# A mixer block of chunked recurrence: triangular systems of 16 head-chunks in one wave instead of two

## The diff under test

The whole set of 16 systems goes through one wave. Each is split in two 64x64 diagonal blocks, one on the upper and one on the lower 64 rows and columns of the array, which are inverted in place in five steps after the first (`corrections`, then `merged`); the off-diagonal corner is formed once at the end. In all 544 products of 64x64 blocks (32 in the first step, 160 corrections, 320 merges, 32 for the corners) stand in place of 272 of 128x128. The pairs of head tiles alternate. The scan takes all 8 heads in each step, with eight output-projection halves between, and each chunk's group norm follows its own scan step. GpSimd keeps two memsets; its row scaling, decay differences and scaled products go to VectorE, the shifted row's weighting goes to ScalarE (`lerp`), and the level masks become constants applied at the eviction. Some lines of the core, with indentation shortened:

```diff
+    half = np.arange(P // 2)
+    for k in range(6):
+        pair = (half[:, None] >> (k + 1)) == (half[None] >> (k + 1))
+        lower = pair & (((half[:, None] >> k) & 1) == 1) & (((half[None] >> k) & 1) == 0)
+        unit = half[:, None] == half[None]
+        put(f"step{k}" if k else "first", np.tile(unit | (lower if k else lower.T), (2, 1)))
...
+    lk = ((AA, KK), (K2, KK))
+    products(0, lk, lk_mm)
+    products(2, lk, lk_mm)
...
+    def tiles(p):
+        one, two = PAIRS[p]
+        for first_rows, second_rows in ((TOP, BOTTOM), (BOTTOM, TOP)):
+            for m in range(4):
+                yield one, m, first_rows
+                yield two, m, second_rows
+    def corrections(k, p):
+        for i, f in enumerate(PAIRS[p]):
+            if k == 1:
+                pe.wait_ge(x1_ev, 2 * p + i + 1)
+                pe.wait_ge(mm_ev, 4 * p + 2 * i + 2)
+            else:
+                pe.wait_ge(xy_ev, 4 * (k - 2) + 2 * p + i + 1)
+        for f, m, rows in tiles(p):
+            ms = slice(64 * m, 64 * m + 64)
+            last = mm(PS[2 * f][rows, ms], ULK[rows, f, m // 2, m % 2, rows], XY[rows, f, ms])
+        last.then_inc(t_mm, 1)
+    def merged(k, p):
+        pe.wait_ge(t_ev, 4 * (k - 1) + 2 * p + 2)
+        for f, m, rows in tiles(p):
+            ms, ys = slice(64 * m, 64 * m + 64), slice(T + 64 * m, T + 64 * m + 64)
+            mm(PS[2 * f + 1][rows, ms], XY[rows, f, ys], TP[rows, f, ms])
+        for f, m, rows in tiles(p):
+            ms, ys = slice(64 * m, 64 * m + 64), slice(T + 64 * m, T + 64 * m + 64)
+            last = mm(PS[2 * f + 1][rows, ys], TP[rows, f, ms], XY[rows, f, ys])
+        last.then_inc(xy_mm, 1)
+    for p in range(2):
+        for i in range(2):
+            first(2 * p + i)
+        for i in range(2):
+            outward(2 * p + i)
+        corrections(1, p)
+    for k in range(1, 6):
+        if k > 1:
+            for p in range(2):
+                corrections(k, p)
+        for p in range(2):
+            merged(k, p)
...
+    pe.wait_ge(xy_ev, 20)
+    for f in range(NF):
+        for m in range(4):
+            ms = slice(64 * m, 64 * m + 64)
+            last = mm(PS[4 + 2 * (f // 2)][BOTTOM, (f % 2) * T + 64 * m:(f % 2) * T + 64 * m + 64],
+                      ULK[TOP, f, m // 2, m % 2, BOTTOM], XY[TOP, f, ms])
+        if f % 2:
+            last.then_inc(t6_mm, 1)
+    pe.wait_ge(yf_ev, 4)
+    for f in range(NF):
+        if f % 2 == 0:
+            pe.wait_ge(t6_ev, f // 2 + 1)
+        for m in range(4):
+            ms = slice(64 * m, 64 * m + 64)
+            last = mm(PS[1 + 2 * (f // 2)][TOP, (f % 2) * T + 64 * m:(f % 2) * T + 64 * m + 64],
+                      TP[BOTTOM, f, ms], yf(f, m)[BOTTOM, BOTTOM])
+        if f % 2:
+            last.then_inc(y12_mm, 1)
...
+    residual(0)
+    fill_in()
+    solved(0)
+    fill_in()
+    states()
+    outputs(0)
+    fill_in()
+    residual(1)
+    mean(0)
+    fill_in()
+    solved(1)
+    variance(0)
+    fill_in()
+    outputs(1)
+    deviations(0)
+    fill_in()
+    mean(1)
+    fill_in()
+    variance(1)
+    fill_in()
+    deviations(1)
+    for c in range(4):
+        pe.wait_ge(yt_ready, 4 + 1)
+        if c < 3:
+            b_half(B_WOUT + 4 + c, 0, XT[:, c, :], 0)
         else:
...
+            b_banks(B_WOUT + 4 + c, XT[:, c, :], 0, 2)
+    for c in range(4):
+        pe.wait_ge(yt_ready, 4 + 2)
+        if c < 3:
+            b_half(B_WOUT + 4 + c, 0, XT[:, c, :], 1)
+        else:
+            b_banks(B_WOUT + 4 + c, XT[:, c, :], 1, 1).then_inc(unit_used, 1)
...
+    def lerp(k):
+        mu = vec("mu_tail") if k == 1 else vec("mu_shift", WIN_COLS[k] // P)
+        act.wait_ge(w_scaled, k + 1)
+        if k >= 2:
+            act.wait_ge(w_mix, k - 1)
+        act.activation(WDF[:, k % 2, :], WRAW[:, k % 2, 0:T], ACT.Copy, scale=mu).then_inc(w_lerp, 1)
...
+    for k in range(1, 6):
+        for p in range(2):
+            for i, f in enumerate(PAIRS[p]):
+                act.wait_ge(xy_mm, 2 * (k - 1) + p + 1)
+                if k < 5:
+                    act.activation(XY[:, f, :], PS[2 * f + 1][:, :], ACT.Copy).then_inc(xy_ev, 1)
+                else:
+                    act.activation(YZ[f // 2][TOP, 4 * (f % 2):4 * (f % 2) + 4, TOP],
+                                   four(PS[2 * f + 1][TOP, T:2 * T]), ACT.Copy)
+                    act.activation(XY[TOP, f, 0:T], PS[2 * f + 1][TOP, 0:T], ACT.Copy).then_inc(xy_ev, 1)
...
-        now, before = WRAW[:, k % 2, 1:T + 1], WRAW[:, k % 2, 0:T]
-        dve.wait_ge(w_scaled, k + 1)
-        dve.tensor_tensor(WDF[:, k % 2, :], before, now, sub).then_inc(own_dve, own.next())
...
-        dve.scalar_tensor_tensor(dst, WDF[:, k % 2, :], mu, now, mul, add).then_inc(w_mix, 1)
...
+        dst = PP[:, i - 14, PAD:] if i >= 14 else WRAW[:, i % 2, 1:T + 1]
+        if 2 <= i < 14:
+            dve.wait_ge(w_mix, i - 1)
+        dve.tensor_tensor(dst, PS[W_BANKS[i % 4]][:, 0:T], WLOW[:, i % 2, :], add).then_inc(w_sum, 1)
+        dve.wait_ge(w_sum, i + 1)
+        dve.tensor_tensor(dst, dst, RRB_MIX, mul).then_inc(w_scaled, 1)
...
+        if i == 15:
+            dve.scalar_tensor_tensor(KK, KK, -1.0, EC, mul, mul).then_inc(own_dve, own.next())
+        if i == 16:
+            dve.tensor_tensor(PR, PR, CC, mul).then_inc(own_dve, own.next())
...
+    def strict(n):
+        f = F_ORDER[n]
+        dve.wait_ge(lk_mm, n + 1)
+        for hh in range(2):
+            dve.tensor_tensor(ULK[:, f, hh, :, :], four(PS[2 * f + hh][:, :]), bc(con("lt"), 4),
+                              mul).then_inc(own_dve, own.next())
         dve.wait_ge(own_dve, own.n)
...
+    def corrected(k, p):
+        for f in PAIRS[p]:
+            dve.wait_ge(t_mm, 2 * (k - 1) + p + 1)
+            dve.tensor_tensor(four(TP[:, f, :]), four(PS[2 * f][:, 0:T]), bc(con(f"step{k}"), 4),
+                              mul).then_inc(t_ev, 1)
...
+    for k in range(2, 6):
+        for p in range(2):
+            corrected(k, p)
+            if k < 4:
+                window_sum(2 * (k - 2) + p)
+            if k == 2:
+                causal(p)
+            elif k == 3:
+                causal(2 + p)
+            elif k == 4:
+                window_mean(2 * p)
+                window_mean(2 * p + 1)
+        if k == 2:
...
-for k in range(13):
-    scale_rows(k)
-pool.wait_ge(k2_ready, 1)
-pool.tensor_tensor(EC, CC, SW, ALU.subtract).then_inc(ec_ready, 1)
...
-scale_rows(13)
...
-for wv in range(2):
...
-            pool.tensor_tensor(M["LEV"].rearrange("p (h c) s -> p h c s", h=2), M["LT"][:, :, 0:2, :],
-                               mask.broadcast_to([P, 2, 2, P]), ALU.mult).then_inc(levmask, 1)
+pool.wait_ge(mm_mm, 4)
+for g in range(2):
+    pool.memset(YZ[g][BOTTOM, :, TOP], 0.0).then_inc(yf_zero, 1)
```

More of the change, by code:

```diff
@@ L73 @@
 _at = 0
-for _name, _n in [("ident", P), ("eps", 1), ("eps_block", 1), ("eps_group", 1), ("swap32", P), ("swap64", P), ("blk", P), ("lt", P), ("gt", P), ("le", P),
-                  ("lev0t", P), ("lev0", P)] + [(f"lev{k}t", P) for k in range(1, 7)] + \
+for _name, _n in [("ident", P), ("eps", 1), ("eps_block", 1), ("eps_group", 1), ("swap32", P), ("swap64", P), ("blk", P), ("lt", P), ("le", P),
+                  ("first", P // 2)] + [(f"step{k}", P // 2) for k in range(1, 6)] + \
                  [("prev", P), ("diag", P), ("invc", 4 * PAD), ("freq", 1), ("sign", 1),
@@ L182, in build, with yf @@
         KTOK = ar(1024 * 3 + 512, RW)
-        RB = ar(1024 * 8, 4, T)
         SQ = IP
         YO = PV
-        GV = EC
+        GV = ar(1024 * 9, NF, P)
         MB = 12 * 1024
[L190 to L194, removed]
+        ULK = ar(MB, 32 * P).rearrange("p (f h m s) -> p f h m s", f=NF, h=2, m=4)
+        MM = ar(MB + 4096, 32 * P).rearrange("p (f h m s) -> p f h m s", f=NF, h=2, m=4)
+        TP = ar(1024 * 2, NF, T)
+        XY = ar(1024 * 8, NF, 2 * T)
+        YZ = [ar(1024 * (4 + 3 * g), 8, P) for g in range(2)]
+        RU = [ar(1024 * (8 + 2 * c), 2, 4 * P) for c in range(NT)]
+        def yf(f, m):
+            return YZ[f // 2][:, 4 * (f % 2) + m, :]
         MX = ar(MB + 512 * 6, NF, T)
@@ L501, in b_unit, with b_banks, b_last @@
                     b_half(n, dn, act, tt, start)
-            def b_last(n, act):
+            def b_banks(n, act, tt, quarters):
                 pe.wait_ge(lo_ready, n + 1)
                 s = n % RING
[L507 to L518, removed]
+                hi = act[:, tt * P:(tt + 1) * P]
+                lo = act[:, T + tt * P:T + (tt + 1) * P]
+                for h in range(2):
+                    ws = slice(512 * h, 512 * h + 512)
+                    bank = PS[2 * tt + h]
+                    mm(bank[:, :], hi, whi[:, s, ws], start=False, stop=False)
+                    mm(bank[:, :], hi, wlo[:, s, ws], start=False, stop=False)
+                    last = mm(bank[:, :], lo, whi[:, s, ws], start=False, stop=True)
+                    if h < quarters:
+                        last.then_inc(quarter_used, 1)
```

(248 more changed lines are left out.)

451 lines of the change are left out of this document (85 added, 366 removed).

## The computation

```python
p = h @ w_in; p_rw = p_rw + (token_shift(p_rw) - p_rw) * mu_shift
def step(state, inp):
    r_t, w_t, k_t, v_t, kk_t, a_t = inp
    sa = jnp.einsum('bhvk,bhk->bhv', state, -kk_t)
    state = (state * w_t[:, :, None, :] + sa[..., None] * (kk_t * a_t)[:, :, None, :]
             + v_t[..., None] * k_t[:, :, None, :])
    return state, jnp.einsum('bhvk,bhk->bhv', state, r_t)
_, y = lax.scan(step, state0, (r, w, k, v, kk, a))
y = group_norm(y) * ln_w + ln_b + bonus          # per head
y_rw = y * g
y_pool = window_means_minus_p(p_pool) @ w_pool * pool_scale
x = x + concat([y_rw, y_pool]) @ w_out
```

## Baseline

| what | us |
|---|---|
| median of 3 runs (range) | 1085.55 (1084.66 to 1090.0) |
| the profiled execution, its span | 1083.81, 1081.8 |
| TensorE busy, VectorE busy, ScalarE busy, GpSimd busy | 1004.6, 716.7, 536.7, 81.3 |
| input projection, from about 216 to 297 | 81 |
| wave 1: products and first masks, then inversion 301.6 to 348.3 | 46.7 |
| wave 1: scan to 368.2 | 20 |
| wave 2: inversion 369.5 to 413.1 | 43.6 |
| wave 2: scan to 433.3 | 20 |
| group norm, rest of the output projection, to 452 | 19 |

### Profiler output for the unedited kernel

One profiled execution on the slowest core, in us unless ns is written; L12 is line 12 of the kernel. 1 busy time (PEld: TensorE's weight loads), 2 busy tenths in 40 slices (PEclk: granted clock), 3 DMA queues, 4 the chain that ended last, 5 costly groups with the idle time before them and its releaser, 6 DMA issues.

```text
span 1081.8 us, 16537 instructions
## 1 busy us (share of the span) xinstructions
PE 1004.6 (93%) x5578; PEld 851.1 (79%) x5578; DVE 716.7 (66%) x1138; ACT 536.7 (50%) x966; POOL 81.3 (8%) x93
## 2 busy tenths in 40 slices
PE   6999999978689899899999998899889999999997
PEld 5888888856488797688888887788778787888885
DVE  4776666566978463677666768578745546766664
ACT  5655555556322021465555556464665536555542
POOL 3002000021333140000000000000210000000000
PEclk9999999989889899999999999899899999999999
DMA  7777666353210010266666664645204435666661
GB/s 199 220 234 219 183 196 188 95 141 94 91 50 17 1 40 1 78 193 198 198 187 189 200 183 137 175 133 162 96 28 136 149 98 156 204 184 194 192 184 71
DMA packets 204893, 153.94 MB, mean 142 GB/s; under 512 B 5947, under 2 KB 190624, under 8 KB 204848
## 3 DMA queue, kind: packets, MB, share of 16 engines
q1 hardware_dynamic: 203760, 151.35, 46.7%
q0 software_dynamic: 1088, 2.00, 0.7%
HBM read 152.28 MB, written 1.05 MB: 142 GB/s over the span
## 4 chain that ended last, share of the span: by engine, by line
PE 77%; DVE 11%; ACT 5%; issue 3%; DMA 2%; SPq 0%; POOL 0%; DVEq 0%; ACTq 0%; POOLq 0%
PE ps L463 76%; DVE wlo L1419 3%; DMA raw<-in_w_ckv 1%; ACT whi L1027 1%; DVE XT L1464 1%; ACT XT L1063 1%; ACT arena L1048 1%; DMA raw<-in_ffn_w_gate 1%; PE ps L533 1%; DVE arena L1696 0%; DVE arena L1704 0%; DVE X L1438 0%; DVE arena L1556 0%; DMA raw<-in_w_down 0%; DVE arena L1554 0%
## 5 line engine op out<-in xcount | busy, mean ns | idle before, releaser
L463 PE MATMUL ps<-XT,whi 128*128 128x512 f32 x1440 | 524.5, 406 | 8.0 <-DVE XT L1464 6.6
L1419 DVE TENSOR_TENSOR wlo<-raw,whi 128x1024 fp32r<-128x1024 f32 x280 | 340.8, 1237 | 118.5 <-ACT whi L1027 98.3
L463 PE MATMUL ps<-XT,wlo 128*128 128x256 f32 x1440 | 405.9, 282 | 0.0
L463 PEld LDWEIGHTS ps<-XT,whi 128*128 128x128 f32 x1440 | 273.4, 190 | 77.8 <-issue 6.3
L1027 ACT ACTIVATE whi<-raw 128x1024 fp32r<-128x1024 f32 x280 | 293.1, 1055 | 53.4 <-PE ps L463 17.7
L463 PEld LDWEIGHTS ps<-XT,wlo 128*128 128x128 f32 x1440 | 274.6, 191 | 3.9 <-issue 0.5
L463 PE MATMUL ps<-whi,H 128*128 128x512 f32 x608 | 178.0, 393 | 3.5 <-issue 2.3
L463 PE MATMUL ps<-arena 128*128 128x128 f32 (+7 forms) x1160 | 144.8, 295 | 15.7 <-DVE arena L1700 5.5
L463 PEld LDWEIGHTS ps<-arena 128*128 128x128 f32 (+3 forms) x1160 | 132.1, 190 | 30.4 <-DVE arena L1700 5.8
L463 PEld LDWEIGHTS ps<-whi,H 128*128 128x128 f32 x608 | 108.9, 188 | 27.4 <-issue 3.4
L463 PE MATMUL ps<-wlo,H 128*128 128x512 f32 x304 | 95.6, 392 | 0.0
(11 more groups left out here) (244 smaller groups left out, 783.7 us busy)
## 6 DMA issues: line engine op xcount, KB each, us to landing
raw<-in_ffn_w_gate SPq DMA_DIRECT2D x44, 512.0 KB, 4.5
raw<-in_ffn_w_up SPq DMA_DIRECT2D x44, 512.0 KB, 3.9
raw<-in_ffn_w_down SPq DMA_DIRECT2D x44, 512.0 KB, 4.5
raw<-in_w_in SPq DMA_DIRECT2D x36, 512.0 KB, 3.9
raw<-in_w_up SPq DMA_DIRECT2D x32, 512.0 KB, 4.5
raw<-in_w_down SPq DMA_DIRECT2D x32, 512.0 KB, 3.5
raw<-in_w_out SPq DMA_DIRECT2D x16, 512.0 KB, 3.3
raw<-in_w_ckv SPq DMA_DIRECT2D x16, 512.0 KB, 4.6
```

The source lines that it names most:

```text
L463: return pe.matmul(o, st, mv, start=start, stop=stop, skip_group_check=True)
L1419: dve.tensor_tensor(wlo[:, n % RING, :], raw[:, n % RAW, :], whi[:, n % RING, :].bitcast(F32), sub).then_inc(lo_ready, 1)
```

## Timing with the edit

New time over old: 0.9561, so faster.

The changed kernel takes 1039.51 us (four runs, 1038.88 to 1040.44) against 1086.95 us for the kernel before (four runs, 1084.66 to 1090.0); the ratio is 0.9561, 95% interval 0.9537 to 0.9585. The profiled execution took 1040.44 us with a span of 1038.5 us, 43.3 us less than the span before.

| stretch | before, us | after, us | difference | forecast |
|---|---|---|---|---|
| mixer's first matmul to first masked product | 97.1 | 89.5 | -7.6 | -6 |
| inversions (46.7 + 44.9, products of the second wave among them; then one from 294.0 to 355.8) | 91.6 | 61.8 | -29.8 | -18 |
| scans, group norm, output projection, up to the second feed-forward's first matmul | 59.7 | 48.2 | -11.5 | -12 |
| everything behind it | 628.9 | 634.5 | +5.5 | 0 |

A forecast was written before the change was run, and what follows sets the result against it. TensorE was taken to set the end where the change acts, its matmuls carrying the chain of waits. Savings of 18 us (inversion), 12 (scan) and 6 (input projection) sum to 36 us off: 1049 us, range 1026 to 1073.

The forecast's parts named there:

- Pace of the 64x64 records: Inversion on TensorE: 1088 records at about 73 ns unoverlapped (79 us), about 45 ns with alternating halves partly overlapping (49 us).
- One wave, 72 us instead of 90 (18 saved): Inversion: 14 us products and masks, 49 us matmuls, 9 us corner blocks, making 72 us instead of 90.
- Evictions below the matmuls: Inversion: VectorE and ScalarE evictions of four steps fit below the 49 us of TensorE matmuls.
- Scan and tail, 47 us instead of 59 (12 saved): One scan pass over eight heads pays waits once: fillers 10 us, matmuls about 23 us, shorter tail; 12 us saved.
- Input projection, 6 us saved: VectorE is the chain, stretched beside GpSimd's sums (2.17 against 0.42 us); about 4 us moves to VectorE, 6 saved net.
- Nothing behind the mixer: From the second feed-forward's first matmul to the end: forecast difference 0 us.
- The way to slower, 1099 us: Inversion: 64x64 records don't overlap (+30 us) and hold TensorE at 1.2 GHz longer (+20 us); slower by over 0.5%: 0.07.

## Review

### Why the prediction was right in direction and size, and where its terms were off

The main cause of the 47 us is the inversion, 29.8 us shorter, and its gain hangs on the order of the 64x64 products: neighbours lie on different halves of the array. With the same matmuls sent half by half, eight products on the upper 64 rows and then eight on the lower, the kernel took 1084.8 us, 0.9959 times the kernel before on the same chip, although it still had one wave, the new scan and no GpSimd sums. Of the 45 us that this cost, some 17 are the records' pace, as measured at the upper clock; the rest is the clock, which such records left at 0.50.

- **Pace of the 64x64 records (forecast: about 73 ns without overlap, 45 with some; 49 us in all).** The mechanism held, the size did not. At the upper clock a record takes 30 ns alternating and 48 ns half by half (measured with the last step alone reordered), so the 960 records of the five steps are 29 us, or would be 46; the 128 others, of the corners and the step ahead of the five, take some 6 us either way. The 272 products of 128x128 before took 544 x 124 ns = 67 us, part of it at the lower clock. By these numbers the smaller block gives about 15 us of TensorE time and the alternation 17. The step that failed is the pace. The 45 ns of the sum was an estimate with no row behind it. The 73 ns was derived from 64-column records with 128 rows of weights in a mixed group, and by it unoverlapped blocks would have been dearer than the old ones.
- **Two costs of losing alternation.** Half by half in all steps the records took 85 ns at a granted clock of 0.50. Then 960 x (48 - 30) = 17 us are lost overlap and 960 x (85 - 48) = 35 us the lower clock, an estimate of 52 us together. 45 show in the time, as the 5.6 us that TensorE waits between the steps of the changed kernel are gone. The clock falls among the waits ahead of the five steps in both kernels. In the changed kernel it is back at 312.2 us, before they begin; in the reordered one the same products ahead of them do not bring it back, and why they differ stays open. What the order does is shown by a kernel whose first two of the five steps alternate and which entered them at 0.50 too: the clock was back at 1 within the first of them, which took 7.41 us for 192 records instead of 5.82. Half by half it stayed low to the end of the five steps.
- **One wave, 72 us instead of 90 (18 saved).** It took 61.8 instead of 91.6: 20 us of products and masks for the 14 forecast, 34 for the 49 of the steps, 7 for the 9 of the corners (whose 64 records the 49 had already held). Products and masks were longer because VectorE's masks of four tiles run one after the other and TensorE waits 1.5 and 3.2 us for them. One wave with half-by-half order at the lower clock took 109 us (295.7 to 404.9), more than the two waves before. At the upper clock it would be at most 61.8 + 17 = 79 us, an estimate, so one wave with smaller blocks keeps at least 13 of the 30 us; no run parts the wave from the block.
- **Evictions below the matmuls.** Half right: TensorE waits only 0.35 us at most steps, but 2.8 us in the second. There VectorE first forms the low parts of the next weight unit, for which it had itself waited on ScalarE, and only then the mask that TensorE waits for:

```profile
321.31 2.36 DVE L1523 TENSOR_TENSOR wlo<-raw,whi 128x1024 fp32r<-128x1024 f32 x2 [5.04 <-ACT whi L1100]
323.58 0.75 DVE L1789 TENSOR_TENSOR arena<-ps,CON 128x256 f32<-128x256 f32 x2
```

- **Scan and tail, 47 us instead of 59 (12 saved).** It took 48.2 instead of 59.7. No run took this apart.
- **Input projection, 6 us saved.** 7.6, and mostly for the stated reason, that GpSimd's sums had stretched VectorE's operations. With GpSimd given 17.7 us of work that nobody waits for (20.1 us before), the first masked product came 6.4 us later, counted from the mixer's first matmul. The kernel took 1044.9 us, 5.4 more by the medians and 3.7 by the ratios.
- **Nothing behind the mixer.** Missed by 5.5 us in the profiled execution. The chain of the changed kernel holds a transfer of cross-attention weights that the chain before does not:

```profile
799.80 5.23 DMA raw<-in_w_co
```

That it makes the difference is not shown: ScalarE stands idle for these weights for 1.3 us in all. In the kernel with extra GpSimd work two such transfers (6.0 and 4.4 us) lie on the chain, and that part takes 632.9 us; in the five kernels that only reorder the inversion's products none does, and it takes 631.2 to 633.4 us. All lie above the 628.9 of the one profile before, and what lengthens that part stays open.

- **The way to slower, 1099 us.** It named lost overlap with the lower clock, and the kernel with its products sent half by half went that way; it ended at 1084.8 because the smaller blocks are cheaper by themselves than the forecast had them.

Sum of the stretches: -7.6 - 29.8 - 11.5 + 5.5 = -43.4 us, by rounding, for 43.3 us of span; the median moved 47.4, the runs before spreading over 5 us. That the time came within 10 us of the forecast is in part luck: the inversion saved 12 us more than forecast, and the part behind the mixer took back 5.5.

### What to carry to other kernels

When a matmul uses a quarter of the array, the order in which neighbours are issued is part of its cost: alternate the row halves (and with them the column halves) and let the two tiles of a pair take any banks. Read the granted clock with the pace of a record before putting a slow stretch down to the matmuls themselves; of the 45 us that one reordering cost here, only some 17 were the matmuls' own pace. And an engine that nobody waits for can still lengthen the chain: beside GpSimd's large products a VectorE operation with two inputs in SBUF took 2.11 instead of 0.48 us.

### What the runs showed of the hardware that was not expected

- With all five steps half by half, TensorE was busy in every microsecond from 330 to 396 us and stayed at a granted clock of 0.50. Entered at 1, 576 such records stayed at 1.00. With only the first two steps half by half, the clock rose where records alternated: 0.50, 0.55 and 1.00 in three stretches of 10 us.
- A 64x64 float32 record took 30 ns alternating and 48 ns half by half at the upper clock. The Trainium skill, "TensorEngine Tiling (Array Packing)", section "Tiling Modes", says that different tiles can load weights and multiply in parallel; the trace agrees, by a factor of 1.6 in pace for these shapes.
- By the medians, the half-by-half order cost 8 us in the last three of five steps, entered at the upper clock, and 15 us in the first two, entered at the lower, though the last three hold half as many records again (576 against 384).
